# Rounding one weight unit further ahead in the first branch of a three-branch block

## The diff under test

For the four pairs of glu, and for all units of q and g and the first three of f, ScalarE's rounding that stands ahead of its wait for VectorE's evacuation goes one unit further: in a `Linear` to unit u+4 instead of u+3, in the pairs to the pair's first unit plus 4 instead of plus 3. The roundings after the wait are unchanged in the text, and find their unit done already.

```diff
                         if self.func is not ACT.Copy:
                             if j < self.n - 1 or self.then is None:
-                                w_hi(act, st, u + SPLIT)
+                                w_hi(act, st, u + SPLIT + (j in self.ahead))
                             st.wait_ge(*reached(f"ev{e}"))
                             st.do(nc.scalar.activation(self.dst(j), self.dst(j), self.func), f"fn{e}")
...
                         if self.of:
-                            w_hi(act, st, u + SPLIT)
+                            w_hi(act, st, u + SPLIT + self.eager)
                         st.wait_ge(*reached(f"gated{e}"))
                         st.do(nc.scalar.activation(SG[:, j, :], SG[:, j, :], self.func), f"pair{e}")
...
-        glu = Pairs("l0.glu", 4, at(0), ACT.Sigmoid, of=1, ready="n0", late=n0, between=glu_dve, between_act=glu_act)
+        glu = Pairs("l0.glu", 4, at(0), ACT.Sigmoid, of=1, ready="n0", late=n0, between=glu_dve, between_act=glu_act, eager=1)
...
-        Linear("l0.q", dst=at(8), func=ACT.Silu, late=n0, between=q_dve, between_act=q_act, between_pe=q_pe)
+        Linear("l0.q", dst=at(8), func=ACT.Silu, late=n0, between=q_dve, between_act=q_act, between_pe=q_pe, ahead=range(4))
...
-        Linear("l0.f", dst=at(12), func=ACT.Sigmoid, late=n0, between=lambda st, j: conv(st, 5 if j < 3 else 0), between_act=f_act)
+        Linear("l0.f", dst=at(12), func=ACT.Sigmoid, late=n0, between=lambda st, j: conv(st, 5 if j < 3 else 0), between_act=f_act, ahead=range(3))
...
-        Linear("l0.g", dst=at(20), func=ACT.Silu, late=n0, between=g_dve, between_act=g_act)
+        Linear("l0.g", dst=at(20), func=ACT.Silu, late=n0, between=g_dve, between_act=g_act, ahead=range(4))
```

More of the change, by code:

```diff
@@ L323, in __init__ @@
                          scale=1.0, alpha=None, pre=(), squares=None, total=False, u_off=0, late=None, first=1, summing=KT + 1,
-                         between=None, rstd_at=1, opening=False, opened=None, between_act=None, between_pe=None, begun=0):
-                self.begun = begun
+                         between=None, rstd_at=1, opening=False, opened=None, between_act=None, between_pe=None, begun=0, ahead=()):
+                self.begun, self.ahead = begun, ahead
                 self.name, self.dst, self.func, self.cols = name, dst, func, cols
@@ L440, in __init__ @@
             def __init__(self, name, n, dst, func, of=0, yh=None, acc=False, ready=None, u_off=0, func2=None, late=None, first=1,
-                         between=None, between_act=None, between_pe=None):
+                         between=None, between_act=None, between_pe=None, eager=0):
+                self.eager = eager
                 self.between, self.between_act, self.between_pe = between, between_act, between_pe
```

## The program it belongs to

```python
def _mixer_hgrn2_conv(h, w_in, w_out, lb, out_norm, dw_w, dw_b, ln_g, ln_b):
    proj = h @ w_in
    qz, fz, iz, gz, glu_a, glu_b = jnp.split(
        proj, [A_WIDTH, 2 * A_WIDTH, 3 * A_WIDTH, 4 * A_WIDTH, 4 * A_WIDTH + B_WIDTH], axis=-1)
    f = lb + (1.0 - lb) * jax.nn.sigmoid(fz.astype(jnp.float32))
    o = _hgrn2_chunkwise(jax.nn.silu(qz), f, iz)
    ...
           * jax.nn.silu(gz.astype(jnp.float32))).astype(h.dtype)
    c = glu_a * jax.nn.sigmoid(glu_b)
    c = _causal_depthwise_conv(c, dw_w, dw_b)
    ...
```

## The kernel as it stood

| what | value |
|---|---|
| median of three runs | 3478.89 us (3477.01 to 3481.8) |
| the profiled execution | 3482.17 us, span 3480.4 us |
| TensorE busy | 3316.3 us, 95% of the span |
| VectorE, ScalarE, GpSimd busy | 38%, 35%, 38% of the span |
| one rounding on ScalarE (line 269) | mean 1053 ns |
| one subtraction on GpSimd (line 3085) | mean 2453 ns |
| VectorE busy from 100 to 180 us | 18.52, 19.20, 19.59 and 19.29 us of each 20 us |
| TensorE busy from 100 to 180 us | 18.77, 14.67, 18.66 and 13.46 us of each 20 us |

### Profiler output for the unedited kernel

The page is one execution under the profiler, slowest core; times in us unless marked ns, Lnnn a source line. Parts: engine busy times, 40 slices in busy tenths (PEclk is TensorE's granted clock), DMA queues, the critical chain, the costliest instruction groups (busy, mean ns, idle before and its releaser), DMA issues. The chain is left out here.

```text
span 3480.4 us, 40962 instructions
## 1 busy us (share of the span) xinstructions
PE 3316.3 (95%) x17376; PEld 2659.2 (76%) x17376; DVE 1334.9 (38%) x1942; ACT 1204.7 (35%) x1816; POOL 1327.5 (38%) x555
## 2 busy tenths in 40 slices
PE   8889999999899999999999879999999999999998
PEld 6678788887687788867677757888678778778886
DVE  8953421214434411232358453001374261133633
ACT  4443422224444322234334223222244432242332
POOL 4744244443253344433252013444334324414443
PEclk9999999999999999999999989999999999999999
DMA  4232122232132222223122022223222212202231
GB/s 154 79 103 86 54 97 97 97 97 92 54 115 79 73 97 97 96 86 105 49 93 98 3 85 85 97 97 96 90 98 96 79 49 97 96 26 97 97 121 67
DMA packets 83005, 302.48 MB, mean 87 GB/s; under 512 B 9060, under 2 KB 10888, under 8 KB 81928
## 3 DMA queue, kind: packets, MB, share of 16 engines
q1 hardware_dynamic: 78368, 280.55, 24.3%
q10 hardware_dynamic: 4456, 19.33, 1.5%
HBM read 290.39 MB, written 9.44 MB: 86 GB/s over the span
## 5 line engine op out<-in xcount | busy, mean ns | idle before, releaser
L3085 POOL TENSOR_TENSOR WL<-RW,WH 128x1024 fp32r<-128x1024 f32 x527 | 1291.8, 2453 | 2125.4 <-ACT WH L269 2124.9
L274 PE MATMUL PS<-XH,WH 128*128 128x512 f32 x2968 | 1169.1, 394 | 51.0 <-DVE XL L932 16.5
L275 PE MATMUL PS<-XL,WH 128*128 128x512 f32 x2968 | 1160.1, 391 | 0.0
L276 PE MATMUL PS<-XH,WL 128*128 128x512 f32 x2968 | 1159.6, 391 | 0.0
L269 ACT ACTIVATE WH<-RW 128x1024 fp32r<-128x1024 f32 x527 | 553.6, 1053 | 819.2 <-PE PS L276 719.1
L274 PEld LDWEIGHTS PS<-XH,WH 128*128 128x128 f32 x2968 | 560.3, 189 | 187.8 <-POOL WL L3085 35.1
L276 PEld LDWEIGHTS PS<-XH,WL 128*128 128x128 f32 x2968 | 560.1, 189 | 117.7
L275 PEld LDWEIGHTS PS<-XL,WH 128*128 128x128 f32 x2968 | 560.5, 189 | 116.7 <-issue 2.2
L274 PE MATMUL PS<-YH,WH 128*128 128x512 f32 (+1 forms) x928 | 350.9, 378 | 15.2 <-DVE YL L877 7.3
L275 PE MATMUL PS<-YL,WH 128*128 128x512 f32 (+1 forms) x928 | 349.4, 377 | 0.0
L276 PE MATMUL PS<-YH,WL 128*128 128x512 f32 (+1 forms) x928 | 349.4, 376 | 0.0
(11 more groups left out here) (523 smaller groups left out, 3187.0 us busy)
## 6 DMA issues: line engine op xcount, KB each, us to landing
RW<-in_units SPq DMA_DIRECT2D x527, 512.0 KB, 3.3
spill<-X ACTq DMA_DIRECT2D x2, 2048.0 KB, 7.1
X<-in_xT SPq DMA_DIRECT2D x8, 256.0 KB, 5.7
A<-spill ACTq DMA_DIRECT2D x1, 2048.0 KB, 8.2
X<-spill ACTq DMA_DIRECT2D x4, 512.0 KB, 6.2
X<-spill ACTq DMA_DIRECT2D x1, 2048.0 KB, 8.4
out_T<-X ACTq DMA_DIRECT2D x4, 512.0 KB, 3.0
spill<-X ACTq DMA_DIRECT2D x1, 1536.0 KB, 5.1
```

What stands on the lines that cost most here:

```text
L274: mm(out, hi, xh, start=first, stop=False)
L275: mm(out, hi, xl, start=False, stop=False)
L276: return mm(out, lo, xh, start=False, stop=last)
L3085: nc.gpsimd.tensor_tensor(WL[:, u % SPLIT, :], RW[:, u % RAW, :], WH[:, u % SPLIT, :].bitcast(F32), ALU.subtract).then_inc(split_done, 1)
```

## A guess before measuring

In the first 180 us VectorE was taken as nearly always busy, with TensorE stopping for weights. Glu, q and f gain nothing at the end; g gives about 3.2 us of 3478.9: 3475.7 us, between 3472.0 and 3478.9.

## Timing with the edit

New time over old: 0.9979, so close to no change.

The kernel with the change took 3470.99 us, the median of 13 runs (3467.64 to 3474.49), beside 3477.89 us before (13 runs, 3475.46 to 3481.8): 6.9 us less. The ratio is 0.9979, with a 95% interval of 0.9972 to 0.9987. The profiled execution of after took 3474.49 us, and the one of before 3482.17 us, both above their medians; they differ by 7.7 us.

What follows compares the result with a forecast made beforehand.

Steps and rivals of the forecast that it cites:

- the forecast's own path: In g: unit 25 rounded 3.0 us earlier, units 26 and 27 move up, unit 28 binds next; about 3.2 us in sum.
- in glu the earlier roundings only make slack: In glu: TensorE hardly stops there, so earlier roundings gain nothing at the end.
- VectorE doesn't wait for TensorE there, so that time stays: Ahead of unit 19: the logarithm follows VectorE's gates, so roundings starting at 126.36 us stay; TensorE arrives sooner and waits longer.
- what q and f gain ends ahead of unit 19: In q and f: short stops go and unit 18 comes forward, but unit 19 isn't moved, so the gain ends there.
- in g unit 25 is rounded 3.0 us earlier: In g: unit 25's rounding moves from 164.87 us to the end of the first silu, 161.86 us.
- 178.2 beside 181.3 us: Unit 28, in the keys: ready at 178.2 us, where TensorE reached it at about 181.3 us before the change.
- its other side: Strongest opposing case: lower TensorE clock ahead of unit 19 and collisions in g lose g's gain and 2 us more: about 3481 us.
- a longer low clock behind a longer stop ahead of unit 19: At unit 19: the longer stop ahead of it lowers TensorE's clock for longer; no separate size given.

## Afterwards

### Why the prediction was wrong

The forecast was a gain of 3.2 us, all of it in g (3475.7 us). The kernel took 3470.99 us, 6.9 us less than before. The main cause of the gain is a time that the forecast held to be fixed: VectorE's own instructions got shorter, because GpSimd's weight subtractions and its taps of the convolution no longer lay on top of them for as long. Two groups of them count. The remainders (line 932: two operations of 128x256 behind each pair of units in glu, with two inputs in SBUF) lost 3.79 us in the trace, and the four gate operations behind f (line 1431), for which the logarithm waits, lost 1.89 us. These 5.7 us, of 7.7 by which the first branch got shorter in the trace, came out ahead of the logarithm, and the gain inside g is the smaller part. That the kernel got faster, as forecast, owes more to this than to the forecast's own path.

- That in glu the earlier roundings only make slack was wrong. With glu's roundings alone moved ahead, the work behind the keys began 3.88 us earlier, and VectorE's four pairs of remainders were 3.80 us shorter. TensorE did hardly stop in glu, as the forecast had it (0.43 us at most between 20 and 80 us, in the kernel before); but the time at stake was VectorE's.
- "VectorE doesn't wait for TensorE there, so that time stays" is the step that failed. It is true that VectorE waited for nothing that the profile shows as a wait. But it stood inside its instructions, which the profile counts as busy: a pair of remainders took 2.6 us beside a subtraction and 0.87 us clear of one. With ScalarE's order kept, and only three more of VectorE's taps put ahead of each pair of remainders, the kernel took 3471.33 us, 6.2 us less than before, with no rounding moved at all.
- That what q and f gain ends ahead of unit 19, the last of i, was right for TensorE's stops: with the roundings of q and f alone moved ahead, the stop there grew from 5.33 to 6.30 us. But the logarithm that ends it came 1.9 us earlier, as GpSimd's tap was over before VectorE's gate operations began (1.92 instead of 3.81 us).
- That in g unit 25 is rounded 3.0 us earlier, and 3.2 us carry through to the end, was right in mechanism and off in size (by the forecast's own figures, 178.2 beside 181.3 us, it is 3.1). With g's roundings alone moved ahead the rounding came 3.0 us earlier, and the work behind the keys 2.07 us. The missing 0.9 to 1.1 us is the collision that the forecast named only as its other side: VectorE's multiplication of 2048 columns, begun beside a subtraction, took 3.17 instead of 2.28 us. So unit 28, whose rounding the forecast left at 174.70 us, was rounded at 175.67.
- The other side also feared a longer low clock behind a longer stop ahead of unit 19. The stop became shorter, 2.91 us. Unit 19, from its first multiplication to the rounding that its end releases, took 7.43 us there, beside 7.16 before, so 0.3 us is the most that this cost.

On what collides: the remainders of the first three pairs ended 0.67 to 0.68 us after the subtraction, in the kernel before and after the change alike, however long they had stood. The Trainium skill, "SBUF — State Buffer", section "Who interferes with whom", says that VectorE and GpSimd share one pair of SBUF ports, that the pair is an exclusive lock, and that a VectorE instruction with two SBUF inputs contends with a GpSimd instruction that reads SBUF. The trace agrees, though it shows the standing and not the port. VectorE's taps, which read one input from SBUF and one from PSUM, took 0.78 us each beside a subtraction (six in 4.69 us, with the taps put first) and no less clear of one (four in 3.11 us, in the kernel before), so putting taps under the subtraction cost nothing. By the same section of the Trainium skill a VectorE instruction with at most one SBUF input, outside the two-port modes, does not contend, and the taps agree with that.

### What to carry to other kernels

An engine that is never idle isn't a fixed clock: look whether its instructions of one shape have one duration, and what the other engine does where they are longer. When a change moves a producer in time, lay its new intervals over the neighbour's instructions that stood still beside it, and price the collisions that go as well as those that come, before pricing waits. In this kernel it paid to put VectorE's work that reads PSUM beside GpSimd's, and the work that reads two SBUF inputs in the gaps. But such a placement holds only as long as the producer keeps its time: moving glu's roundings one unit ahead gained 3.9 us with VectorE's order as it was, and cost 4.0 us once the taps stood ahead of the remainders, as the subtractions then fell on the remainders and on a sum behind them.

### What the runs showed of the hardware

- A VectorE instruction that stands for GpSimd is shown as busy and not as waiting: a pair of 128x256 remainders, 0.87 us clear of GpSimd, took up to 3.27 us beside it. With the change VectorE's busy total fell by 4.9 us with the same 1942 instructions.
- Blocking goes both ways. With the change the multiplication of g, begun at 158.78 us, ended 2.16 us after the subtraction that it stood behind (159.79 us); the next subtraction, begun at 160.55 beside it, took 3.62 us instead of 2.4.
- A VectorE operation of 128x512 with one tensor input in SBUF (and two scalars per partition from there) and no PSUM operand collides too: the four gate operations took 1.92 us clear of GpSimd and 3.79 to 3.81 us beside the end of a subtraction (118.40 us, in the kernel before) and the tap behind it (to 121.50).
